# Layer 0's weights by gather instead of plain loads, with the small loads moved to the SP queue

### What is the reference?

```python
def reference(x, ...):
    h = x
    # layer 0: differential attention, 16 heads, relative bias, chunk mask
    h = h + diff_attention(rms_norm(h, a_norm[0]), a_w_qkv[0], ..., a_w_o[0], rel_bias, 0)
    h = h + peer(rms_norm(h, ffn_norm[0]), peer_w_query[0], peer_sub_keys[0], peer_u[0], peer_v[0])
    k_sh, v_sh = shared_kv(h, kv_norm, kv_w, kv_k_norm)
    # layer 1: sliding-window attention over the shared keys and values
    h = h + sliding_window_attention(rms_norm(h, b_norm[0]), k_sh, v_sh, b_w_q[0], ..., b_w_o[0], rel_bias)
    h = h + peer(rms_norm(h, ffn_norm[1]), peer_w_query[1], peer_sub_keys[1], peer_u[1], peer_v[1])
    return h

def peer(h, w_query, sub_keys, u, v):
    # 8 heads, 16 experts each: top-k on two score tables of 128 keys
    ue, ve = u[experts], v[experts]
    a = gelu(einsum('thkd,td->thk', ue, xt))
    return einsum('thk,thkd->td', g * a, ve)
```

### What was edited?

The first eight units of `qkv` (those that fill the ring) stay plain loads by SP. The other 40 of `qkv` and all of `o0` and `pq0` are put, together with layer 1's weights, into one table, and GpSimd fetches each unit with an indirect DMA whose row numbers come from `fetch`. On the odd cores these numbers too are past the end for all but eight partitions. The store and the loads of the relative bias, and the loads of `subk`, `g_row`, `copies` and `g_last`, move to SP's queue, in the order that GpSimd had. GpSimd adds the mask just ahead of the gathers of units 15, 24, 36 and 46. Its first issue is now the load of `fetch`. Some small buffers change places in memory.

```diff
+MASK_AHEAD = (15, 24, 36, 46)
-def by_queue(name):
-    return name in QUEUED
+def by_queue(unit):
+    return unit < RING
+FETCH_AT = {}
+for _unit, (_name, _i) in enumerate(RING_ORDER):
+    if not by_queue(_unit) and _name[0] not in "uv":
+        FETCH_AT[_name, _i] = len(FETCH_AT)
...
-        def fetch_pool(g, name, n):
-            for i in range(n):
+        def fetch_pool(g, name, first, n):
+            for i in range(first, n):
                 unit = RING_AT[name, i]
+                if name == "qkv" and unit in MASK_AHEAD:
+                    bias_mask(g, MASK_AHEAD.index(unit))
                 wait_free(g, unit)
+                at = FETCH_AT[name, i]
                 g.indirect_dma_start(place(unit), None, d["fetched"], bass.IndirectOffsetOnAxis(ap=fetch[:, at:at + 1], axis=0),
-                                     bounds_check=FETCHES * P - 1, oob_is_err=False).then_inc(landing(unit), 16)
+                                     bounds_check=P * len(FETCH_AT) - 1, oob_is_err=False).then_inc(landing(unit), 16)
+        def bias_mask(g, q):
+            if q == 0:
+                g.wait_ge(consts, 16 * N_CONST)
+            g.wait_ge(bias_in[q], 16 * SKEW)
+            nc.gpsimd.tensor_tensor(bias(q), bias(q), pmask[:, :].unsqueeze(1).to_broadcast([P, MAPS // KVH, T]), ALU.add).then_inc(bias_ready, 1)
...
         def _(sp):
...
-            for unit, (name, i) in enumerate(RING_ORDER):
+            for unit, (name, i) in enumerate(RING_ORDER[:RING]):
                 if unit == 1:
                     sp.dma_start(xf[:, :], d["x_far"]).then_inc(far_in, 16)
-                if by_queue(name):
-                    wait_free(sp, unit)
-                    sp.dma_start(place(unit), d[name][i]).then_inc(landing(unit), 16)
+                sp.dma_start(place(unit), d[name][i]).then_inc(landing(unit), 16)
+            sp.wait_ge(brow_ready, 1)
+            sp.dma_start(d["brow"], brow_sb[0:MAPS, :].unsqueeze(1).to_broadcast([MAPS, P // SKEW, RELS])).then_inc(brow_stored, 16)
+            sp.wait_ge(brow_stored, 16)
+            for q in range(KVH):
+                if q == 1:
+                    sp.wait_ge(turned, QUARTERS * S_O0)
+                    sp.wait_ge(sq_ready, QUARTERS * (N_FAR + 1))
+                if q >= 2:
+                    sp.wait_ge(own_bias, 2 * (q - 1))
+                for r in range(SKEW):
+                    src = bass.AP(d["brow"].tensor, q * (MAPS // KVH) * (P // SKEW) * RELS + P - 1 - r,
+                                  [[RELS - SKEW, P // SKEW], [P // SKEW * RELS, MAPS // KVH], [1, T]])
+                    sp.dma_start(bias(q)[r::SKEW], src).then_inc(bias_in[q], 16)
...
         def _(g):
+            g.dma_start(fetch[:, :], d["fetch"]).then_inc(fetch_in, 16)
             g.dma_start(buckets[:, :], d["buckets"]).then_inc(rel_in, 16)
             g.dma_start(rel[:, :], d["rel"]).then_inc(rel_in, 16)
             g.dma_start(ga[:, :], d["ga"]).then_inc(ga_in, 16)
...
             nc.gpsimd.memset(kT[:, :, :, :], 0.0).then_inc(kT_zeroed, 1)
...
-            for q in range(KVH):
-                bias_load(q)
-                if q == 0:
-                    g.wait_ge(consts, 16 * N_CONST)
-                bias_mask(q)
...
+            g.wait_ge(fetch_in, 16)
+            fetch_pool(g, "qkv", RING, GROUPS["qkv"] * PIECES // 2)
+            fetch_pool(g, "o0", 0, GROUPS["o0"] * PIECES // 2)
+            fetch_pool(g, "pq0", 0, GROUPS["pq0"] * PIECES // 2)
             experts_pool(g, 0)
-            g.wait_ge(psc_done, 4)
-            g.dma_start(subk[:, :, :], d["subk"][1]).then_inc(subk_in, 16)
-            for name, n in FETCHED:
-                fetch_pool(g, name, n)
+            for name, n in BEHIND0:
+                fetch_pool(g, name, 0, n)
             experts_pool(g, 1)
```

More of the change, by code:

```diff
@@ L63 @@
 WEIGHTS = [("qkv", 3 * D // NB), ("o0", D // NB), ("pq0", D // NB), ("kv", 1)]
-QUEUED = ("qkv", "o0", "pq0")
+STAGE0 = ("qkv", "o0", "pq0")
 QKV = (("q", 0), ("k", 0), ("q", 1), ("k", 1), ("v", 0), ("q", 2), ("k", 2), ("v", 1), ("q", 3), ("k", 3), ("v", 2), ("v", 3))
@@ L150 @@
     _group += _n
-for _name in QUEUED:
+for _name in STAGE0:
     for _i in range(GROUPS[_name] * PIECES // 2):
@@ L154 @@
 _ring_experts(0)
[L155 to L158, removed]
+BEHIND0 = (("kv", PIECES // 2), ("bq", OWN_UNITS), ("o1", OWN_UNITS), ("pq1", OWN_UNITS))
+for _name, _n in BEHIND0:
     for _i in range(_n):
         _ring(_name, _i)
-FETCHES = sum(n for _, n in FETCHED)
 _ring_experts(1)
@@ L185 @@
             _place = (FIRST_WIDE + _place) % RING
-    _at = _place, by_queue(_name)
+    _at = _place, by_queue(_unit)
     _joined = _name[0] == "v" and not lone(int(_name[1]), RING_ORDER[_unit][1])
@@ L266, in build @@
         idle = sb("idle", [P, 1])
-        fetch = sb("fetch", [P, FETCHES], U32)
+        fetch = sb("fetch", [P, len(FETCH_AT)], U32)
         gcol = sb("gcol", [P, 4])
@@ L281, in build @@
         rstd = sb("rstd", [P, 6])
-        osum = sb("osum", [P, HEADS])
-        orstd = sb("orstd", [P, HEADS])
+        with ExitStack() as c:
+            osum = sb("osum", [P, HEADS], c=c)
+            orstd = sb("orstd", [P, HEADS], c=c)
+        mx1 = sb("mx1", [P, KVH, 4])
+        es1 = sb("es1", [P, KVH, 4])
         psums = sb("psums", [P, 2, 16])
@@ L287, in build @@
         den = sb("den", [P, 3, 2])
-        rden = sb("rden", [P, 8, 2])
+        with ExitStack() as c:
+            rden = sb("rden", [P, 8, 2], c=c)
+        den1 = sb("den1", [P, KVH, 4])
         ratio = sb("ratio", [P, 3, 1])
-        mx1 = sb("mx1", [P, KVH, 4])
-        es1 = sb("es1", [P, KVH, 4])
-        den1 = sb("den1", [P, KVH, 4])
         with ExitStack() as c:
@@ L359, in build @@
         x_in = [sem(f"x_in{c}") for c in range(QUARTERS)]
-        start_in, rel_in, ga_in, consts, subk_in = map(sem, ("start_in", "rel_in", "ga_in", "consts", "subk_in"))
+        start_in, rel_in, ga_in, consts, subk_in, fetch_in = map(sem, ("start_in", "rel_in", "ga_in", "consts", "subk_in", "fetch_in"))
         far_in, g_in, kv_turned, kv_op = map(sem, ("far_in", "g_in", "kv_turned", "kv_op"))
@@ L392, in build @@
         dve_step = sem("dve_step")
-        N_CONST = 11
+        N_CONST = 10
         def freed(unit):
@@ L411, in landing @@
             joined = name[0] == "v" and not lone(int(name[1]), k)
-            return landed[by_queue(name)][PLACE[unit - joined]]
+            return landed[by_queue(unit)][PLACE[unit - joined]]
         def place(unit):
@@ L1295, in experts_pool @@
                                          bounds_check=2 * EXPERTS - 1, oob_is_err=False).then_inc(landing(unit), 16)
-        def fetch_pool(g, name, n):
-            for i in range(n):
+        def fetch_pool(g, name, first, n):
+            for i in range(first, n):
                 unit = RING_AT[name, i]
-                at = FETCH0[name] + i
+                if name == "qkv" and unit in MASK_AHEAD:
+                    bias_mask(g, MASK_AHEAD.index(unit))
                 wait_free(g, unit)
+                at = FETCH_AT[name, i]
                 g.indirect_dma_start(place(unit), None, d["fetched"], bass.IndirectOffsetOnAxis(ap=fetch[:, at:at + 1], axis=0),
-                                     bounds_check=FETCHES * P - 1, oob_is_err=False).then_inc(landing(unit), 16)
+                                     bounds_check=P * len(FETCH_AT) - 1, oob_is_err=False).then_inc(landing(unit), 16)
[4 more added lines that the diff above has]
+            nc.gpsimd.tensor_tensor(bias(q), bias(q), pmask[:, :].unsqueeze(1).to_broadcast([P, MAPS // KVH, T]), ALU.add).then_inc(bias_ready, 1)
         def experts_dve(v, layer, mark, marked):
@@ L1392, in _ @@
                     sp.dma_start(ident[:, :], d["ident"]).then_inc(start_in, 16)
-            for unit, (name, i) in enumerate(RING_ORDER):
+            for unit, (name, i) in enumerate(RING_ORDER[:RING]):
                 if unit == 1:
                     sp.dma_start(xf[:, :], d["x_far"]).then_inc(far_in, 16)
-                if by_queue(name):
-                    wait_free(sp, unit)
-                    sp.dma_start(place(unit), d[name][i]).then_inc(landing(unit), 16)
+                sp.dma_start(place(unit), d[name][i]).then_inc(landing(unit), 16)
[12 more added lines that the diff above has]
+                    sp.dma_start(bias(q)[r::SKEW], src).then_inc(bias_in[q], 16)
+            sp.wait_ge(bias_ready, KVH)
+            sp.dma_start(subk[:, :, :], d["subk"][0]).then_inc(subk_in, 16)
+            sp.wait_ge(consumed, PIECE0["o0"])
+            sp.dma_start(g_row[:, :], d["g_ffn0"].to_broadcast([P, D])).then_inc(g_in, 16)
+            sp.wait_ge(xg_ready, QUARTERS)
+            sp.wait_ge(s_min, HEADS)
+            sp.wait_ge(own_bias, 2 * KVH)
+            sp.dma_start(copies[:, :], d["copies"]).then_inc(copies_in, 16)
+            for q in range(COPIES):
```

(31 more changed lines are left out.)

### What does the profiler show before the change?

How to read it: one execution, slowest core, us unless ns; L and a number is a source line. 1 busy time by engine, 2 the same in 40 slices (tenths; PEclk the granted TensorE clock), 3 DMA queues, 4 the chain that set the end, 5 groups by cost and what they waited for, 6 DMA issues and landing times.

```text
span 1501.6 us, 12220 instructions; the slowest of 8 cores (1483.5 to 1501.6 us)
## 1 busy us (share of the span) xinstructions
PE 1168.9 (78%) x3972; PEld 576.9 (38%) x3972; DVE 854.1 (57%) x1539; ACT 427.1 (28%) x903; POOL 342.0 (23%) x310
## 2 busy tenths in 40 slices
PE   6799999999987777777877777778998465565655
PEld 4677777756542233322322222323544211111111
DVE  5577677536876666666645445445223685445444
ACT  6456666445322212212211111112231121111111
POOL 3030220000152222222222122234341232222230
PEclk9889999999999999999999999999999777877777
DMA  9965765579699999999999999999999879999998
GB/s 300 299 218 186 222 227 184 176 261 311 244 422 426 430 427 427 428 428 429 428 428 429 427 428 429 427 429 420 421 420 378 373 321 429 427 429 428 428 428 330
DMA packets 50959, 551.89 MB, mean 368 GB/s; under 512 B 6272, under 2 KB 6512, under 8 KB 8656
## 3 DMA queue, kind: packets, MB, share of 16 engines
q0 software_dynamic: 38352, 464.54, 74.1%
q1 hardware_dynamic: 12544, 86.58, 16.9%
HBM read 549.78 MB, written 1.31 MB: 367 GB/s over the span
## 4 chain that ended last, share of the span: by engine, by line
DMA 54%; PE 30%; DVE 8%; issue 5%; ACT 2%; POOL 1%; POOLq 0%; DVEq 0%; ACTq 0%
DMA wide_w<-in_uv,idx 23%; DMA raw<-in_uv,idx 15%; DMA wide_h<-in_uv,idx 9%; PE ps L520 5%; PE ps L522 5%; PE ps L521 5%; PE ps L508 4%; PE ps L1363 3%; DMA raw<-in_qkv 3%; PE ps L1026 3%; DMA wide_h<-in_uv,lone 2%; DMA raw<-in_uv,lone 2%; PE ps L1015 2%; DVE wide_w L1318 1%; DVE wlo L458 1%
## 5 line engine op out<-in xcount | busy, mean ns | idle before, releaser
L1363 PE MATMUL ps<-raw,diag 128*128 128x512 f32 (+1 forms) x768 | 332.3, 694 | 134.9 <-ACT diag L1341 131.1
L1318 DVE CUSTOM_DVE_ANT_0 raw<-raw,xg 128x2048 f32<-128x2048 f32 x96 | 220.1, 2292 | 160.5 <-DMA raw<-in_uv,idx 160.5
L1363 PEld LDWEIGHTS ps<-raw,diag 128*128 128x128 f32 (+1 forms) x768 | 116.3, 190 | 353.0 <-ACT diag L1341 216.3
L1345 ACT ACTIVATE ga<-ua,rstd 128x1 f32<-128x1 f32 x192 | 56.5, 294 | 677.4 <-DVE ua L1318 677.4
L458 DVE TENSOR_TENSOR wlo<-raw,whi 128x1024 fp32r<-128x1024 f32 x128 | 164.3, 1287 | 97.6 <-ACT whi L451 96.8
L1286 POOL DMA_INDIRECT raw<-in_uv,idx x94 | 117.4, 1248 | 439.1 <-DVE ua L1318 174.3
L1363 PE MATMUL ps<-wide_w,diag 128*128 128x512 f32 (+1 forms) x384 | 160.6, 667 | 68.7 <-ACT diag L1341 68.7
L1363 PE MATMUL ps<-wide_h,diag 128*128 128x512 f32 (+1 forms) x384 | 161.4, 677 | 64.6 <-ACT diag L1341 63.8
L520 PE MATMUL ps<-whi,hT 128*128 128x512 f32 x384 | 164.5, 428 | 24.5 <-DVE wlo L458 22.4
L451 ACT ACTIVATE whi<-raw 128x1024 fp32r<-128x1024 f32 x128 | 134.2, 1060 | 101.6 <-PE ps L522 82.6
L1318 DVE CUSTOM_DVE_ANT_0 wide_w<-wide_w,xg 128x2048 f32<-128x2048 f32 x48 | 110.0, 2292 | 88.2 <-DMA wide_w<-in_uv,idx 88.2
(11 more groups left out here) (253 smaller groups left out, 1019.4 us busy)
## 6 DMA issues: line engine op xcount, KB each, us to landing
raw<-in_qkv SPq DMA_DIRECT2D x48, 1024.0 KB, 10.7
raw<-in_o SPq DMA_DIRECT2D x16, 1024.0 KB, 5.4
raw<-in_pq SPq DMA_DIRECT2D x16, 1024.0 KB, 8.2
bias_sb<-bias_rows POOLq DMA_DIRECT2D x32, 128.0 KB, 7.8
raw<-in_uv,idx POOLq DMA_INDIRECT x94, 31.3
h<-in_x_window SPq DMA_DIRECT2D x4, 256.0 KB, 6.4
xf<-in_x_far SPq DMA_DIRECT2D x1, 1024.0 KB, 13.9
g_row<-in_g_ffn POOLq DMA_DIRECT2D x1, 1024.0 KB, 4.9
```

The costliest lines, as they stand in the source:

```text
L1318: nc.vector.tensor_tensor_reduce(out=rows, in0=rows, in1=xg[:, :], scale=1.0, scalar=0.0, op0=ALU.mult, op1=ALU.add, accum_out=b["ua"][:, ...
L1345: nc.scalar.activation(b["ga"][:, k:k + 1], b["ua"][:, k:k + 1], ACT.Gelu_apprx_tanh, scale=rstd[:, norm:norm + 1]).then_inc(gelu_done, 1)
L1363: last = nc.tensor.matmul(to, peers[layer]["diag"][:, k % DIAGS, 0:width], place(unit)[:, q * NB:(q + 1) * NB], start=(k == 0), stop=(k == ...
```

### How fast was the old version?

| | |
|---|---|
| time, median of 3 runs | 1506.12 us (1503.5 to 1507.91) |
| profiled execution, its own time | 1503.74 us |
| span of its slowest core (core 6) | 1501.6 us |
| spans of the even cores 0, 2, 4 | 1498.2, 1497.1, 1499.0 us |
| spans of the odd cores 1, 3, 5, 7 | 1492.4, 1483.5, 1492.7, 1494.1 us |
| busy PE, DVE, ACT, POOL | 78%, 57%, 28%, 23% |

### What happened to the run time?

Run time stayed within half a per cent, up by 0.39%.

The changed kernel took 1512.67 us (1509.94 to 1514.06) beside 1506.16 us for the kernel before on the same chip: a ratio of 1.0039, with a 95% interval of 1.0028 to 1.0051. The profiled execution has a span of 1508.2 us. The even cores rose from 1497-1502 us to 1505-1508 us.

What follows compares the result with a forecast made beforehand. The prediction took transfers competing across cores to hold the kernel where the change acts first, stalling TensorE from 60 to 90 us. Terms -19 - 2 + 0.6 + 2 = -18 us gave 1488 us, range 1478 to 1501.

Steps and rivals of the forecast that it cites:

- a step that the forecast priced at 2 us: Layer 0: four mask additions of 4.6 us now also stop VectorE or the gathers at other moments, costing about 2 us.
- The stall's size: TensorE, 60 to 90 us: about 10 us of work in 30 us; whole stall and clock dip go, -19 us.
- the stall goes because the odd cores stop reading: Units from the ninth on: odd cores stop reading them, gathers land at up to 428 GB/s, so the whole stall goes.
- The 2 us that the query projection should gain: Query projection, after TensorE's unbroken busy stretch from 80 to 330 us: faster landings may give 2 us.
- The one more issue ahead of the gain load: Kernel start: one more issue ahead of the gain load that starts the chain, costing 0.6 us.
- TensorE-bound stretches gain nothing from faster landings: From 80 to 330 us TensorE is busy without a break, so faster landings bring nothing there.
- the experts behind: Expert stages after layer 0's weights: bound by DMA on the even cores, they simply start earlier.
- strongest way to the other side: First mask addition: its bias load comes still later on SP's queue, the ring of eight drains, TensorE stalls; about 1515 us.

### Why was the prediction wrong?

Forecast was 1488 us, from 1506; measured were 1512.7 us. The points in the kernel are named by VectorE's 128 splits of weight pieces in layer 0, which come in the same order in both kernels: the 15th, the 25th and the last one start at 51.4, 82.4 and 408.9 us before and at 56.7, 82.3 and 417.9 us after, as means of the four even cores.

- **The main cause of the loss is where two mask additions now fall, a step that the forecast priced at 2 us.** GpSimd adds the mask four times, 4.6 us each, and a VectorE operation that it meets does not get on: one of 1.2 us lasted 5.95 us, one of 0.5 us lasted 5.42 us. In the kernel before an addition started when its bias had landed. In the changed one it starts right behind a gather, and that gather was released by the end of a VectorE split, so two of the additions each meet one certain VectorE operation, the same on all eight cores. The first of these has the attention's score step behind it, the second is a step of the attention itself, and TensorE waits 2.5 us each time. From the 25th split to the last the even cores took 326.6 us before and 335.7 us after. With the four additions cut to one element and all gathers kept, it was 326.6 us again and the kernel took 0.9941 of the time of the kernel before; with two of them one gather earlier, it was 328.3 us and 0.9993, where the change had 1.0039. The forecast said that the additions would stop VectorE or the gathers "at moments of their own"; what it missed is that the gathers tie those moments to VectorE's own order. The Trainium skill, page "SBUF — State Buffer", section "Who interferes with whom", says that a VectorE instruction with two SBUF inputs contends with a GpSimd instruction that reads SBUF, and that their shared pair of ports is an exclusive lock. The 5.95 us agree.
- **The stall's size was read from one core.** The forecast took 19 us to be gained between 60 and 90 us, from the slowest core. From the 15th to the 25th split that core took 38.7 us, but the other even cores 31.0, 26.7 and 27.5 us; after the change all four took 25 to 26 us. So the stall did go, but the mean gain is 5.4 us, not 19, and 12.7 us on that one core; and the end is set by the slowest core, which the others were near (1497 to 1502 us).
- **That the stall goes because the odd cores stop reading failed as a mechanism.** When the odd cores were made to read all of these units again, that stretch still took 26.0 us (one trace), and the even cores still moved 334 to 348 GB/s from 15 to 50 us, where they had 341 to 347 with the change and 293 to 303 before it. What did shorten the stretch is not shown.
- **The forecast put no price on the gathers beside the first eight loads.** The gathers begin at some 22 us, when the first place is free, and run beside plain loads that are needed sooner. The 15th split came 5.3 us later, which takes back the whole gain of the stall. With the gathers held until the eighth plain load had landed it came at 51.2 us, the 25th came 3.5 us earlier than in the changed kernel, and the time was 1.0002 of the kernel before. The Trainium skill, page "DMA: Bandwidth & Descriptors", section "Queues, rings and completion order", says that each DMA engine takes turns between the queues that have work. The later start of the 15th split agrees with that, as it stands beside a rate of core 6 that rose from 303 to 347 GB/s between 15 and 50 us.
- **The 2 us that the query projection should gain did not come.** Its 32 splits took 89.8 us before and 91.1 us after. The one more issue ahead of the gain load, forecast at 0.6 us, put that load's issue off by 0.54 us.
- **Right:** that TensorE-bound stretches gain nothing from faster landings (without the additions, 326.6 and 326.8 us from the 25th split on, with and without gathers), and that the experts behind start and end by the same shift. The forecast's strongest way to the other side, a later first bias load, did not come: GpSimd's wait for it fell from 35.6 to 12.7 us.
- **The sum as measured**, even cores, up to the last split: +5.3 - 5.4 + 9.1 = +9.0 us; the spans of the four rose by 8.2 us in the profiled executions, and the medians by 6.5 us.
- **Left open:** whether without any additions the gathers gain something (0.9941 against 0.9963, the intervals overlap), and how much of the early loss the later landing of the very first unit makes up (the first split came 1.4 us later, before any gather ran; it varies by 4 us between cores).

### What carries over to other kernels?

An operation off the critical path that can block a critical engine is paid for by its place, not its length: when it is moved, ask what releases it now, which operation of the other engine it will meet, and whether the engine behind has work in stock there. Work that is moved to a second queue no longer stands behind the first; if the first carries what is needed sooner, hold the second back until it has landed. The size of a stall is read from several cores, since one core's longest stall is not what the slowest core can gain.

### What was not expected of the hardware?

- VectorE was blocked by operations of GpSimd that the profile shows as starting later. The operation of 0.5 us that began at 176.53 us lasted until 181.95 us, though the addition is shown from 177.08 to 181.66 us; only the gather's issue (176.06 to 177.05 us) ran when it began. Which of the two held it first was not tried. Gathers alone, with the additions cut to one element, never drew a split beyond 1.29 us on any core.
- A small operation is held up just as long: in the kernel before, `psums<-psums` with 8 elements per partition and one input, usually 0.17 us, lasted 3.9 us beside the second addition on two cores. So it is not only operations with two inputs in SBUF that are held up.
- The same wait of TensorE was dearer on some cores than on others. On all eight cores of the changed kernel it waited some 2.5 us between the 33rd and the 37th split. On cores 0, 1, 3, 6 and 7 the granted clock then fell from 1.00 to 0.50 for 3.41 us, its lower level of 1.2 GHz, and these splits took 16.5 to 16.6 us. On cores 2, 4 and 5 the clock stayed at 1.00, and they took 15.0 us. In the kernel before it was 11.1 to 12.3 us. So the wait and what hangs on it cost about 3 us, and the clock 1.6 us more where it fell.
- The loads of the bias, 128 KB each, landed in 3.8 us (median) from the SP queue, and in 7.8 us from GpSimd's in the kernel before. There the first of them was issued at 36.3 us, among the plain loads, and in the changed kernel at 61.3 us; queue and traffic were not told apart.
